# State copies in jobs 17 to 61 instead of jobs 4 to 20, each behind the last weight load

**Trace summary.** How to read it: one execution, slowest core, us unless ns; L and a number is a source line. 1 busy time by engine, 2 the same in 40 slices (tenths; PEclk the granted TensorE clock), 3 DMA queues, 4 the chain that set the end, 5 groups by cost and what they waited for, 6 DMA issues and landing times.

```text
span 502.8 us, 9277 instructions; the slowest of 8 cores (495.4 to 502.8 us)
## 1 busy us (share of the span) xinstructions
PE 452.3 (90%) x3797; PEld 415.3 (83%) x3797; DVE 295.7 (59%) x558; ACT 217.8 (43%) x437; POOL 35.7 (7%) x71
## 2 busy tenths in 40 slices
PE   0649799879909999999999999999999999999997
PEld 0217699769909999899999999999888888899997
DVE  0565776833237218896879345545466556669942
ACT  3133745524225216544545343446654344564430
POOL 0000000009000970000000000000000000000000
PEclk9957999969958999999999998999999999999999
DMA  7999969999962104322454665674532343237541
GB/s 224 330 341 325 324 170 201 205 164 165 171 190 79 49 16 173 107 96 106 148 169 147 202 209 192 180 285 148 179 124 97 127 161 113 84 125 258 183 150 42
DMA packets 28793, 84.96 MB, mean 169 GB/s; under 512 B 3328, under 2 KB 13368, under 8 KB 26976
## 3 DMA queue, kind: packets, MB, share of 16 engines
q1 hardware_dynamic: 23568, 79.66, 53.7%
q10 hardware_dynamic: 5184, 4.72, 2.7%
HBM read 78.52 MB, written 16.87 MB: 190 GB/s over the span
## 4 chain that ended last, share of the span: by engine, by line
PE 73%; DMA 20%; DVE 2%; ACT 2%; issue 1%; SPq 1%; DVEq 0%
PE ps L1276 20%; PE ps L1278 19%; PE ps L1277 19%; DMA w_raw<-in_ws 10%; DMA ada_in<-in_ada 7%; DMA V<-in_gada 4%; PE ps L1483 3%; PE ps L1331 2%; PE ps L1465 1%; PE ps L1445 1%; PE ps L1392 1%; PE ps L1309 1%; PE ps L1447 1%; DVE wL L920 1%; PE ps L1404 1%
## 5 line engine op out<-in xcount | busy, mean ns | idle before, releaser
L920 DVE TENSOR_TENSOR wL<-w_raw,wH 128x1024 fp32r<-128x1024 f32 (+1 forms) x68 | 95.6, 1411 | 49.8 <-ACT wH L684 49.8
L1276 PE MATMUL ps<-wH,hH 128*128 128x256 f32 x288 | 86.9, 302 | 15.2 <-DVE kst L968 15.2
L684 ACT ACTIVATE wH<-w_raw 128x1024 fp32r<-128x1024 f32 (+1 forms) x68 | 81.4, 1203 | 26.5 <-DMA w_raw<-in_ws 26.3
L1276 PE MATMUL ps<-clsH,wH 128*128 128x258 f32 x288 | 85.6, 297 | 0.0
L1278 PE MATMUL ps<-wL,hH 128*128 128x256 f32 x288 | 84.2, 292 | 0.0
L1277 PE MATMUL ps<-wH,hL 128*128 128x256 f32 x288 | 84.2, 292 | 0.0
L1278 PE MATMUL ps<-clsL,wH 128*128 128x258 f32 x288 | 82.4, 286 | 0.0
L1277 PE MATMUL ps<-clsH,wL 128*128 128x258 f32 x288 | 82.2, 285 | 0.0
L1276 PEld LDWEIGHTS ps<-wH,hH 128*128 128x128 f32 x288 | 58.2, 202 | 19.6 <-DVE wL L920 14.8
L1276 PE MATMUL ps<-wH,clsH 128*128 128x256 f32 x224 | 64.5, 288 | 0.0
L1277 PE MATMUL ps<-wH,clsL 128*128 128x256 f32 x224 | 62.9, 281 | 0.0
(11 more groups left out here) (227 smaller groups left out, 789.3 us busy)
## 6 DMA issues: line engine op xcount, KB each, us to landing
w_raw<-in_ws SPq DMA_DIRECT2D x56, 512.0 KB, 3.9
w_raw<-in_ws SPq DMA_DIRECT2D x12, 1024.0 KB, 6.1
ada_in<-in_ada SPq DMA_DIRECT2D x8, 1024.0 KB, 14.7
out_skv<-in_state SPq DMA_DIRECT2D x22, 340.0 KB, 15.1
x_raw<-in_xc SPq DMA_DIRECT2D x3, 1536.0 KB, 17.4
V<-in_gada SPq DMA_DIRECT2D x8, 512.0 KB, 11.9
out_kv<-kst ACTq DMA_DIRECT2D x22, 128.0 KB, 2.1
out_skv<-in_state SPq DMA_DIRECT2D x8, 344.0 KB, 16.4
```

The source lines that it names most:

```text
L684: nc.scalar.activation(slot_of(wH, n), slot_of(w_raw, n), ACT.Copy).then_inc(w_hi, 1)
L920: nc.vector.tensor_tensor(slot_of(wL, n), slot_of(w_raw, n), f32(slot_of(wH, n)), ALU.subtract).then_inc(w_lo, 1)
L1276: nc.tensor.matmul(out, sH, mvH, start=(i == 0), stop=False)
```

**Old kernel.**

| | before |
|---|---|
| median of three runs | 509.47 us (508.98 to 517.58) |
| profiled execution, its own time | 504.62 us |
| its span on the slowest core (core 5) | 502.8 us |
| spans of the eight cores | 495.4 to 502.8 us |
| TensorE busy | 452.3 us, 90% of the span |
| VectorE, ScalarE busy | 295.7 us (59%), 217.8 us (43%) |
| the state copies: 31 issues | issued from 56.1 to 125.5 us, 15.5 us median to landing |
| HBM read, written | 78.52 MB, 16.87 MB |

**Task.**

```python
h = rms_norm(x, norm_g) * (1.0 + scale) + shift      # scale, shift, gate from silu(c) @ w_ada
proj = h @ w_in                                      # q, k, v, z_a, u_b, z_b, g_a, g_b
# branch A: three groups of dilated windows (128,1), (512,4), (2048,16), combined by their softmax sums
# branch B: trailing means over 2/4/8/16 rows, linear map; both gated and projected, merged, projected
# for each sample row, the state of each group moves by one row and takes the new one at its end:
new_buf = jnp.stack([k_all, v_all], axis=2)[:, Lb + S - keep:]
```

**Modification.** The schedule of the copies is now a table: one piece in each of the jobs 17, 18, 19, 21, 22, 25, 27, 28, 29, 31, 32, 33 and 61, two pieces in each of 30, 34, 37, 40, 43, 46, 49, 53 and 57. Ahead of a job's pieces the sync engine waits, besides the count of finished products, until the weight load that was issued last has landed. Nothing else changes; pieces, sizes and queue stay.

```diff
-                COPY_FROM, COPY_TO = 4, 20
+                COPY_AT = {**{n: 1 for n in (17, 18, 19, 21, 22, 25, 27, 28, 29, 31, 32, 33)}, **{n: 2 for n in (30, 34, 37, 40, 43, 46, 49, 53, 57)}, 61: 1}
                 copies = 0
                 for n in range(len(JOBS)):
...
-                    while copies < len(pieces) and n >= COPY_FROM and copies * (COPY_TO - COPY_FROM) <= (n - COPY_FROM) * len(pieces):
+                    if n in COPY_AT and copies < len(pieces):
+
+                        last = max(u for u in range(len(UNITS)) if UNITS[u]["after"] is None or UNITS[u]["after"] <= n)
                         sp.wait_ge(proj_done, n)
-                        copy_piece(copies)
-                        copies += 1
+                        sp.wait_ge(w_landed[UNITS[last]["slot"]], landed_count[last])
+                        for i in range(copies, min(copies + COPY_AT[n], len(pieces))):
+                            copy_piece(i)
+                        copies = min(copies + COPY_AT[n], len(pieces))
```

**Effect.** The edit saved 3.2% of the run time.

| | before | after |
|---|---|---|
| median of the runs, that of before in the same session | 513.53 us | 498.24 us (492.27 to 505.75) |
| ratio of the undisturbed runs, 95% interval | | 0.9679 [0.9622, 0.9737] |
| profiled execution, its own time | 504.62 us | 493.54 us |
| its span on the slowest core | 502.8 us (core 5) | 491.7 us (core 2) |
| median of the cores of each die | 499.2 and 500.0 us | 486.3 and 486.0 us |

The kernel is 3.2% faster. Both medians hold runs in which one die ran at a lower clock, which is why they stand further up than the profiled executions; the ratio leaves those out. On 509.47 us, the time ahead of the change, 0.9679 is 16.4 us. The two profiled executions lie closer together, 11.1 us between their slowest cores: the one of before took 504.62 us, which is 4.4 us under the lowest of that kernel's other runs, 508.98 us.

The account below looks back on a forecast made before the run. TensorE was taken to bound the kernel nearly everywhere, standing still in the middle only for late loads. From 509.47 us, 21.6 us off for waits and low clock and 2 us back gave 489.9, rounded to 490 us; range 482 to 499 us.

Parts of the forecast that it names:

- Two waits lie inside the stretch of the copies: At about 100 us and at 137 us TensorE waits for transfers sharing DMA engines with the copies; both waits go, 17.3 us.
- the gate waits: At about 100 us the gate products wait twice for their weights, 5.1 us in all; moving the copies removes this.
- the long wait: At 137 us job 27 waits 12.2 us for the split of its weight block; moving the copies removes this.
- the low clock behind them: TensorE's granted clock is 0.77 and 0.80 over 10 us after the two waits, costing 2.3 + 2.0 = 4.3 us.
- the lag of three jobs: In jobs 21 to 61 loads delayed by pieces stay mostly inside this lag; 2 us off, shared with VectorE.
- VectorE may hold back some jobs: VectorE, busy in the earlier waits, may delay some jobs once they are gone; shares the 2 us with later loads.
- The strongest way to end slower: Pairs in jobs 34 to 57 delay three loads by 12.2 us each: 524.5 us; slower by over 2% had chance 0.03.

**Why the prediction was right in its cause and short by its give-back.**

The forecast was 490 us with 482 to 499 us as its range, and the time came out inside it. The median came out at 498.24 us, and the ratio of the undisturbed runs, 0.9679 [0.9622, 0.9737], makes it 493.1 us on the 509.47 us that the forecast started from: a gain of 16.4 us where 19.6 us had been forecast.

The main cause, stated outright: before the change the 31 pieces of the state copy went out around and ahead of the gate loads and of the load issued after job 20 (the weight block of job 27), through the same queue and the same set of DMA engines. That load took 19.5 us to land on core 5, and TensorE stood still for 12.0 to 15.9 us on account of it, depending on the core; with the copies moved it took 5.6 us there. The wait is gone with it. With no copies at all the kernel took 0.9542 [0.9503, 0.9581] of before, which is the whole of what they cost, and with only the wait for the landing of the last load added to the old schedule it took 0.999: the move does it, the added wait nothing.

Point by point:

- **Two waits lie inside the stretch of the copies and both are theirs.** Right. The kernel without copies has neither. With 16 pieces put back into jobs 4 to 12 the gate waits returned (7.1 us on the slowest core) and the long wait did not.
- **The long wait is job 27 waiting for the split of its weights.** Wrong in the place and the route, though not in the sum. The products that follow the wait are those of job 25, whose weights had landed long before. ScalarE waited 11.8 us for the late load at the split that its program has at step 23, VectorE stood behind it, and the key tile of job 22 kept its PSUM bank until 149.6 us. The row that was read (12.2 us of TensorE's weight loads, ended by VectorE's low parts) names what ended last by the profile; the timelines of the other two engines show why.
- **The two waits sum to 17.3 us and the low clock behind them to 4.3 us, 21.6 us in all.** Close. By the issue times of its loads the kernel without any copies was 20.4 us ahead of the one before at job 35 (median of the cores), and by the timed runs it gained 23.3 us in all (0.9542 on 509.47 us); with the change as made the lead at job 35 was 18.3 us, on core 5, where the rows were read, 18.3 us as well. The clock part holds on that core: at 95 to 115 us the granted clock is 1.00, the 2.4 GHz level, where it was 0.72 and 0.77, a mix with 1.2 GHz. It isn't the same on every core: on core 2 of before it was 0.97 at 105 to 115 us and 1.00 at 150 to 160 us. The Trainium skill, page "TensorE: Matmul & The Clock Gate", section "HAM oscillation — how this bites in real kernels", describes a matmul loop that starts slow again after each DMA wait. The traces here agree in part: with the pairs issued right ahead of each load, core 2 had 0.66 at 170 to 180 us, around a wait of 4.9 us, and 0.78 and 0.73 at 220 to 240 us, around waits of 4.6 and 3.7 us, but still 1.00 at 270 to 280 us, with waits of 2.0 and 1.0 us. The gate waits were read from the core that had the most of them, 5.1 us; the least of the eight cores had 0.3 us.
- **The pieces among the later loads cost little, since those loads stay inside the lag of three jobs: 2 us off, shared with VectorE.** This is the step that failed, by size. From job 35 to job 63 the lead shrank from 18.3 to 13.4 us, 4.9 us, and up to 7.7 us on one core; by the timed runs 6.9 us lie between the kernel without copies (23.3 us gained) and this one (16.4), though these ran in different sessions. The lag of three jobs is where ScalarE splits a block, and TensorE's own sample-row products read the raw block at the same step, directly at its landing. A load issued behind job n is wanted as job n+3 starts, which was 5.7 to 6.1 us later for the loads behind jobs 35 to 51. Before the change these loads landed in 5.0 to 5.5 us (medians of the eight cores), so the slack was about a microsecond or less, and what a pair adds beyond it TensorE waits for at once, six times on core 2 in this stretch. On that core a landing of 7.4 us gave a wait of 1.85 us and one of 7.6 us a wait of 1.4 us. With no pairs after job 33 the lead stayed (18.7 and 18.6 us).
- **VectorE may hold back some jobs.** Hardly. On core 5 TensorE's waits for key tiles of VectorE, the long one left out, were 2.0 us before, 2.6 us with all copies out and 2.9 us with the change as made (60 to 300 us), so less than 1 us is new.
- **The strongest way to end slower: the pairs delay the loads behind them.** As the change is made they do, but by 1 to 2 us a load and not by 12.2 us. It was no idle rival: the same pairs issued some 3 us later, right ahead of each load, made the kernel 8.0% slower than before by the medians, 3 to 6% on the six cores that had no low clock away from the waits. Part of that is that each load was then also issued 1.2 to 2.0 us later, behind the pair.
- **The landing wait.** The prediction gave it no part. It has one, it seems, a small one, and by the traces against its aim: it pushes a pair toward the next load, from 7.3 to 4.1 us ahead of it. With it taken out the loss over jobs 35 to 63 was 2.2 instead of 4.9 us, and the kernel took 0.959 [0.9541, 0.9639] of before against 0.9679 [0.9622, 0.9737]. The intervals touch and the two ran in different sessions, so the size of that difference stays open; its direction is that of the landing times, 5.6 against 6.7 us on core 2.

How the transfers share the engines is shown here only by these times. The Trainium skill, page "DMA: Bandwidth & Descriptors", section "Queues, rings and completion order", says that each engine consumes the descriptors of one ring in order. That agrees with what was measured on core 2: a load 1.2 us behind a pair lands in 8.5 us, while a load 3 us ahead of one pair and 7.3 us behind another lands in 5.6 us, only 0.5 us over a load with no pair near. All pieces and loads go out on one queue in every kernel here, so no run separates the order in that queue from the mere traffic of the copies in DRAM; the same pieces issued from another engine's queue would.

**What to carry to other kernels.**

Background copies are placed by what they stand ahead of, not by the mean load of the DMA engines: put them right behind a load and as far as possible ahead of the next one (with 7.3 us of room the pairs cost 2.2 us here, with 4.1 us 4.9 us), and into stretches where no load is due at all. A wait that holds a copy until the last load has landed does the opposite if the next load follows soon. Nor should a copy be issued between the end of a job and the load that this end sets free: it makes the load late by its own issue. And before calling a load's lag slack, list every reader of the raw buffer: the first to wait on the landing sets it, here the small product of a sample row. An engine that waits in program order for a late load also holds the banks of tiles behind it, so a load can stop the matmuls well ahead of its first use.

**What the runs showed of the hardware that was not expected.**

- A longer landing costs nothing up to the slack and is waited for in full beyond it. With the loads wanted 5.7 to 6.1 us after the job's end, landing medians of 5.1, 5.6 and 6.7 us on core 2 cost 0.1, 2.2 and 4.9 us over 28 jobs (medians of the cores). With the pairs right ahead of the loads, 8.5 us of landing and 1.2 us and more of late issue cost 46.5 us. That is more than the waits: on core 2 they make 27.3 us of 40.7 us, and with a granted clock that fell to 0.66 in a stretch of 10 us around them TensorE lost about half as much again.
- The transfer in front is hurt less than the one behind. On core 2 a load lands in 5.6 us with a pair issued 3 us later, and in 5.1 us with none; the medians of all cores are 5.1 to 6.6 us against 4.9 to 5.5 us.
- A piece of 340 KB, DRAM to DRAM, takes a median of 15.1 us to land when the pieces are issued at the rate of the old schedule and 5.1 us when they are spread, at the same number of bytes.
- Two cores of a die can stay at a low granted clock with no wait near while the others do not: in the execution with the pairs right ahead of the loads, core 0 had 0.81 at 330 to 340 us with TensorE busy throughout, core 2 of the same die 0.99.
